# The first loads of a two-block model: order of the loads, and two opening blocks made one

### Which function is being tuned?

```python
def rms_norm(x, g, eps=NORM_EPS):
    xf = x.astype(jnp.float32)
    y = xf * lax.rsqrt(jnp.mean(xf * xf, axis=-1, keepdims=True) + eps)
    return (y * g.astype(jnp.float32)).astype(x.dtype)

def swiglu(h, w_in, w_out):
    gate, up = jnp.split(h @ w_in, 2, axis=-1)
    return (jax.nn.silu(gate) * up) @ w_out

def first_block(x, norm_ffn1, ffn1_in, ffn1_out, ...):
    for l in range(DEPTH):
        x = x + 0.5 * swiglu(rms_norm(x, norm_ffn1[l]), ffn1_in[l], ffn1_out[l])
        ...
# in second_block
        m = jax.nn.silu(c) @ mod_w[l] + mod_b[l]
        mc = jax.nn.silu(c_ctx) @ mod_w[l] + mod_b[l]
```

### Which lines change?

The two opening blocks become one, `first_stage`. SyncE asks for the conditions first, then for the residual in two transfers, one for each token half with a semaphore of its own, then for the gains and the first 512 columns of the constants (the identity matrix is in them), then for the same two weight tiles. ScalarE takes the SiLU and the squares in the same block, each when its data is there. The rest of the constants is asked for inside the first `swiglu`, after the second `side_weights` tile and before the third weight tile.

```diff
-def load_stage(k, pairs, ahead=None):
+def first_stage(k, a, lam, wts):
     nc = k.nc
+    S = k.sem
     with nc.Block() as block:
         @block.sync
         def _(sp):
-            for dst, src in pairs:
-                sp.dma_start(dst, src).then_inc(k.sem["loaded"], 16)
-            if ahead is not None:
-                preload(k, sp, ahead)
-            sp.wait_ge(k.sem["loaded"], 16 * len(pairs))
+            sp.dma_start(k.cond[:, :], a["cond_columns"]).then_inc(S["got"], 16)
+            for j in range(NT):
+                sp.dma_start(k.X[:, j, :], a["x"][0, j * P:(j + 1) * P, :]).then_inc(S[f"part_in{j}"], 16)
+            sp.dma_start(k.gains[:, :], a["gain_columns"]).then_inc(S["loaded"], 16)
+            sp.dma_start(k.C[:, 0:BANK], k.table_dram[:, 0:BANK]).then_inc(S["loaded"], 16)
+            preload(k, sp, wts)
+            sp.wait_ge(S["loaded"], 32)
+
+        @block.scalar
+        def _(act):
+            o = Ops(nc, act, False)
+            act.wait_ge(S["got"], 16)
+            o.fn(k.cond[:, :], k.cond[:, :], ACT.Silu)
+            for j in range(NT):
+                act.wait_ge(S[f"part_in{j}"], 16)
+                for half in range(2):
+                    o.fn(k.junk[:, :], k.X[:, j, half * BANK:(half + 1) * BANK], ACT.Square,
+                         total=k.squares[:, j, half:half + 1])
+
+        @block.vector
+        def _(dve):
+            for l in range(DEPTH):
+                init = 0.8 - 0.6 * math.exp(-0.3 * l)
+                nc.vector.memset(lam[:, l, 0:1], init)
+                nc.vector.memset(lam[:, l, 1:2], 1.0 - init)
     k.clear()
...
-def swiglu(k, gain, w_in, w_out, ahead, side_part):
+def swiglu(k, gain, w_in, w_out, ahead, side_part, extra=()):
...
                 sp.wait_ge(S["turned"], KC)
                 side.load(sp, 1)
+                for dst, src in extra:
+                    sp.dma_start(dst, src).then_inc(S["loaded"], 16)
                 for t in range(2, IN):
...
                 side.end(sp)
+                if extra:
+                    sp.wait_ge(S["loaded"], 16 * len(extra))
...
-    swiglu(k, gain(0), w_first, sum_weights(mat("ffn1_out"), NF, after(w_first)), w_proj, side(range(0, 12)))
+    swiglu(k, gain(0), w_first, sum_weights(mat("ffn1_out"), NF, after(w_first)), w_proj, side(range(0, 12)),
+           [(k.C[:, BANK:], k.table_dram[:, BANK:])] if l == 0 else ())
...
-        load_stage(k, [(k.C[:, :], k.table_dram), (k.cond[:, :], a["cond_columns"]), (k.gains[:, :], a["gain_columns"]), (k.X[:, :, :], a["x"][0].rearrange("(j p) d -> p j d", p=P))], w_first[0])
         with ExitStack() as c:
             lam = k.sb("lambda_table", [P, DEPTH, 2], ctx=c)
-            with nc.Block() as block:
-                @block.vector
-                def _(dve):
-                    for l in range(DEPTH):
-                        init = 0.8 - 0.6 * math.exp(-0.3 * l)
-                        nc.vector.memset(lam[:, l, 0:1], init)
-                        nc.vector.memset(lam[:, l, 1:2], 1.0 - init)
-
-                @block.scalar
-                def _(act):
-                    o = Ops(nc, act, False)
-                    square_pieces(k, act, o, None)
-                    o.fn(k.cond[:, :], k.cond[:, :], ACT.Silu)
-            k.clear()
+            first_stage(k, a, lam, w_first[0])
```

### What does the profiler show before the change?

The page is one execution under the profiler, slowest core; times in us unless marked ns, Lnnn a source line. Parts: engine busy times, 40 slices in busy tenths (PEclk is TensorE's granted clock), DMA queues, the critical chain, the costliest instruction groups (busy, mean ns, idle before and its releaser), DMA issues. The chain is left out here.

```text
span 3288.7 us, 45326 instructions
## 1 busy us (share of the span) xinstructions
PE 2873.9 (87%) x16786; PEld 1918.8 (58%) x16786; DVE 2142.2 (65%) x3990; ACT 1310.8 (40%) x2973; POOL 575.4 (17%) x516
## 2 busy tenths in 40 slices
PE   7999988899999998879988999997778789777777
PEld 5877787678787778757856765432322555233222
DVE  5755665577575576566744577777775577777774
ACT  4433432344443353054423434444443334444443
POOL 0000000000000000000000024444444034444442
PEclk9999999899999999999997999999999999999999
DMA  7745201377585530126754269999999699999997
GB/s 267 266 170 169 86 3 41 128 257 276 184 281 186 178 111 3 41 80 241 262 218 162 84 261 427 427 427 426 427 427 427 234 391 426 427 427 427 427 427 313
DMA packets 252571, 858.38 MB, mean 261 GB/s; under 512 B 15031, under 2 KB 138807, under 8 KB 179517
## 3 DMA queue, kind: packets, MB, share of 16 engines
q0 software_dynamic: 73728, 536.90, 38.8%
q1 hardware_dynamic: 178622, 318.59, 27.7%
HBM read 847.05 MB, written 8.39 MB: 260 GB/s over the span
## 5 line engine op out<-in xcount | busy, mean ns | idle before, releaser
L3206 POOL DMA_INDIRECT raw_weights<-peer_rows,expert_ids x208 | 232.8, 1119 | 2281.2 <-DVE expert_ids L148 1993.5
L447 PE MATMUL banks<-weight_parts_hi,normedT_hi 128*128 128x512 f32 (+2 forms) x1152 | 459.3, 399 | 38.0 <-DVE weight_parts_lo L1147 12.0
L3316 PE MATMUL banks<-raw_weights,diagonals 128*128 128x512 f32 x832 | 404.8, 630 | 85.2 <-ACT diagonals L181 85.0
L449 PE MATMUL banks<-weight_parts_hi,normedT_lo 128*128 128x512 f32 (+2 forms) x1152 | 448.5, 389 | 0.0
L448 PE MATMUL banks<-weight_parts_lo,normedT_hi 128*128 128x512 f32 (+2 forms) x1152 | 448.0, 389 | 0.0
L3316 PE MATMUL banks<-query_weights,diagonals 128*128 128x512 f32 x704 | 336.2, 618 | 61.2 <-ACT diagonals L181 61.1
L3316 PEld LDWEIGHTS banks<-raw_weights,diagonals 128*128 128x128 f32 x832 | 156.9, 198 | 325.1 <-ACT diagonals L181 171.9
L157 DVE CUSTOM_DVE_ANT_0 modulation<-raw_weights,normed 128x1024 f32<-128x1024 f32 x208 | 255.1, 1226 | 139.6 <-DMA raw_weights<-peer_rows,expert_ids 129.0
L3316 PE MATMUL banks<-modulation,diagonals 128*128 128x512 f32 x512 | 246.7, 619 | 58.9 <-ACT diagonals L181 58.8
L181 ACT ACTIVATE gelu<-dots 128x1 f32<-128x1 f32 x512 | 101.9, 199 | 477.5 <-DVE dots L157 476.8
L157 DVE CUSTOM_DVE_ANT_0 modulation<-query_weights,normed 128x1024 f32<-128x1024 f32 x176 | 215.7, 1226 | 112.3 <-DMA query_weights<-peer_rows,expert_ids 102.7
(11 more groups left out here) (402 smaller groups left out, 4940.1 us busy)
## 6 DMA issues: line engine op xcount, KB each, us to landing
raw_weights<-ffn_in SPq DMA_DIRECT2D x88, 1024.0 KB, 7.6
side_weights<-mod_tiles SPq DMA_DIRECT2D x48, 1024.0 KB, 5.3
raw_weights<-ffn_out SPq DMA_DIRECT2D x44, 1024.0 KB, 5.9
raw_weights<-w_in SPq DMA_DIRECT2D x28, 1024.0 KB, 5.0
query_weights<-peer_w_q SPq DMA_DIRECT2D x16, 1024.0 KB, 10.9
raw_weights<-w_in SPq DMA_DIRECT2D x10, 1536.0 KB, 6.5
raw_weights<-w_branch SPq DMA_DIRECT2D x8, 1024.0 KB, 6.9
raw_weights<-w_out SPq DMA_DIRECT2D x8, 1024.0 KB, 6.2
```

The source lines that it names most:

```text
L447: nc.tensor.matmul(out, lhs.hi, rhs.hi, start=start, stop=False)
L449: return nc.tensor.matmul(out, lhs.lo, rhs.hi, start=False, stop=stop)
L3206: nc.gpsimd.indirect_dma_start(out=ring.rows(g), out_offset=None, in_=table, in_offset=bass.IndirectOffsetOnAxis(ap=ids[:, n, t:t + 1], ax ...
L3316: last = nc.tensor.matmul(k.bank(2 * j + half), diag[:, g % DIAGS, :], ring.rows(g)[:, D + half * BANK:D + (half + 1) * BANK], start=t == ...
```

### What were the times without the change?

| what | value |
|---|---|
| time, median of 3 runs | 3282.35 us (3281.87 to 3284.14) |
| the profiled execution's own time | 3290.93 us |
| its span | 3288.7 us |
| busy share of PE, DVE, ACT, POOL | 87%, 65%, 40%, 17% |
| mean granted TensorE clock | 0.962 |
| DMA rate from 10 to 12 us | 386 GB/s |
| first `side_weights` transfer asked for | 18.54 us |
| wait of TensorE in the first pair, between 30 and 130 us | 3.0 us, once, at 41.52 us, for `weight_parts_lo` of the second tile |
| the same pair's first three casts of whole weight tiles (ScalarE) | start at 33.34, 42.38, 55.26 us |

### What happened to the run time?

About level: a run takes 0.25% less time than it did.

The changed kernel takes 3274.09 us (median of 7 runs, 3271.12 to 3284.00) against 3283.59 us for the kernel before in the same sitting (7 runs, 3281.28 to 3286.11). The ratio is 0.9975 with a 95% interval of 0.9964 to 0.9985: 8.2 us saved by the ratio, with 4.9 to 11.8 us inside the interval (the medians lie 9.5 us apart). In a second sitting it took 3276.42 us against 3285.27 us, ratio 0.9972 (0.9959 to 0.9985).

The account below looks back on a forecast made before the run. The prediction took the opening to be bound by SyncE's asking, held back by queued data, then ScalarE's part, with nothing overlapping. 6.2 + 2.9 - 0.5 = 8.6 us gained gave 3273.8 us, range 3271.0 to 3278.0 us.

Parts of the forecast that it names:

- The asking ends the first block, and ScalarE's part disappears behind it, 6.2 us: Opening before the first feed-forward pair: ScalarE's part ends before SyncE's asking for weights does, giving 18.54 - 12.34 = 6.2 us.
- Taking 1.13 MB out from ahead of the weights brings the end of the asking 2.9 us forward, to about 9 us: First block: without 1.13 MB the queue drains 2.9 us earlier at 386 GB/s; asking ends near 9 us.
- The first cast loses some 0.5 us to the landing of the first weight tile and comes at 12.0 us: Pair's start: the cast wants the first weight tile at 11.5 us, about when it lands; perhaps 0.5 us lost.
- The sum, 8.6 us, and 3273.8 us: Whole kernel: 6.2 + 2.9 - 0.5 = 8.6 us gained, 3273.8 us predicted.
- The rest of the constants delays the third weight tile by 2.9 us and TensorE does not feel it, as the slack is 4.5 us: First pair: low part ready at 50.45 us, TensorE ends the tile before at about 54.9 us; 2.9 us delay fits.
- If the asking were not shortened, 6.2 us would be left: Opening: if the smaller queue does not shorten the asking, only 6.2 us are gained: 3276.2 us, within 0.2%.
- Later blocks only shift: After the opening: later blocks only move earlier, and the opening's gain of 8.6 us reaches the end.
- The way to a slower kernel, a third and fourth tile late past the slack: First pair: late tiles and TensorE's clock falling after waits eat over 9 us, 3284 us; chance of slower 0.02.

### Why was the prediction right, and where a term was off?

The main cause: ScalarE's sums of squares and SiLU, which had a block of their own between 12.34 and 18.54 us, now run while the weights are asked for and fetched. With this merging alone, and the loads in their old order, the first product of the pair came 5.4 us earlier, and the kernel took 3280.06 us against 3285.27 us, 5.2 us less (ratio 0.9985, 0.9976 to 0.9994); a sitting before it had given 3.1 us less (0.9982 to 1.0007). The rest comes from the 1.13 MB of constants that left the way of the weights. That is worth 3.1 us at the first cast once ScalarE's part is hidden; with ScalarE's part in a block of its own, the new loads brought the first product only 1.0 us forward, and the time, 3283.77 us against 3283.47 us, could not be told from before. The changed kernel, in the sitting of the 3280.06 us, took 3276.42 us, 8.9 us less; its first product came 7.9 us earlier in the first trace (15.94 us against 23.80 us).

- *The asking ends the first block, and ScalarE's part disappears behind it, 6.2 us.* Right for the changed kernel: ScalarE ends at 8.27 us, the asking at 10.00 us. With the second weight tile asked for later, the next block started at 8.5 us, as soon as ScalarE was done, so the asking was what held it. By the Trainium skill, "ScalarE: Activation LUTs", section "What ACT_TABLE_LOAD costs", a switch to another set of functions takes 1283 ns for the load and about 1380 ns of drain. The trace agrees on the load, with 1.28 us for each of the two in ScalarE's part before; it shows no drain beside them, as the first square starts 1.29 us after the load at 12.34 us.
- *Taking 1.13 MB out from ahead of the weights brings the end of the asking 2.9 us forward, to about 9 us.* The term that was mis-sized: 1.85 us and not 2.9 us. The asking ended at 10.00 us, 1.85 us earlier (at 10.63 us in a second trace of the changed kernel), and the pair began at 10.44 us, not 9.5 us. The 1.13 MB are worth their price (they are 1129 KB of 1024 bytes, 3.0 us at 386 GB/s): with the whole table put back ahead of the weights the asking ended at 13.06 us instead of 10.00 us, and the first cast came at 15.92 us instead of 12.80 us, 3.1 us later. What failed is that the new order and cut of the loads was taken as free. With the same bytes ahead of the weights, small transfers and the residual first, the first 12 us moved 3.38 MB; with the large table first they moved 3.77 MB, and the cast came 1.1 us earlier, at 14.85 us. The asking ended at 12.15 and 12.09 us with the two blocks made one and the old order, and at 13.06 us with the same bytes in the new order. So some 0.9 us of the 3.1 us went to the new order, and 0.3 us are gone already with the blocks made one (12.15 us against 11.85 us), for a reason that the traces don't show. The kernel before moved 50 GB/s in the first 2 us and then 305, 358 and 418 GB/s in steps of 2 us, the changed one 4, 287, 311 and 361 GB/s. Whether the order or the residual in two transfers costs this stays open, as no run parted them.
- *The first cast loses some 0.5 us to the landing of the first weight tile and comes at 12.0 us.* Right in kind, it waits 0.27 us for the weights; late in time, 12.80 us, for the reason above. The prediction had the tile arrive at about 11.5 us or a little after; it landed at 12.8 us, only 1.7 us earlier than before. This landing is now the limit: starting the pair's block 1.9 us sooner moved the first product from 15.94 to 16.15 us, which is no gain.
- *The sum, 8.6 us, and 3273.8 us.* The first product came 7.9 us earlier in one trace (6.2 us of ScalarE's part, 1.9 us of asking, less 0.2 us) and 7.1 us in another. The measured median, 3274.09 us, lies 0.3 us from the forecast, but that is partly luck: the opening gave 0.7 us less than the sum, the median for before had moved up by 1.2 us in the new sitting, and the spread of single runs (3271 to 3284 us) is larger than the miss.
- *The rest of the constants delays the third weight tile by 2.9 us and TensorE does not feel it, as the slack is 4.5 us.* Right: ScalarE's wait for that tile grew from 3.40 to 6.10 us, and TensorE had the same single wait of 3.0 us, on the tile before.
- *If the asking were not shortened, 6.2 us would be left.* Too high. With the constants whole and ahead, other ends take over. In the old order it is ScalarE, kept waiting by the residual behind the constants (5.4 and 5.9 us left at the first product); in the new order it is the asking, which ends at 13.06 us, and the first weight tile, which lands at 15.9 us instead of 14.5 us (4.7 us left).
- *Later blocks only shift.* Not contradicted by the times: merging alone timed 3.1 and 5.2 us against 5.4 and 5.9 us in its openings, the whole table ahead of the weights 5.0 us against 4.7 us, and the changed kernel 9.5 and 8.9 us against 7.9 and 7.1 us. In single traces the lead wanders: 7.9 us at the first product, 8.1 us at 1815 us, 11.0 us at 2605 us (2605.3 us before, 2594.3 us after, for the last matmul of one line). Whether the changed kernel gains more than its opening does stays open: its medians say 1.6 to 1.8 us more, but the interval of the ratio (0.9964 to 0.9985, or 4.9 to 11.8 us) holds both.
- *The way to a slower kernel, a third and fourth tile late past the slack.* It did not come: 1.8 us of slack were left.

### What carries over to other kernels?

At the start of a kernel, write down for each block which of three things ends it: the asking for transfers, the landing of data, or an engine's work; a stage that only needs early data belongs under the asking and the landing, not behind them. Before moving a load out of the way, look for the next limit behind it (here the first weight tile, 0.3 us away), for that caps the gain. A load can be moved to a later place at no cost when the wait it lengthens has slack at the engine that bounds the stage, and the slack is read from when that engine would next need the data, not from how long another engine waits for it. A gain of 0.2% needs the opening's trace as well as the times, as single runs of this kernel spread by as much as 0.5%.

### What did the runs show of the hardware?

- Asking for a transfer is not of constant cost. In the kernel before, the first weight transfer of 1 MB took 0.47 us to ask for, the next three 2.26, 3.63 and 2.57 us, while later pairs took about 1.0 us for two. With 1.13 MB less ahead the second took 0.61 us instead of 2.26 us. So data still queued holds SyncE up, and with it the block's end.
- A small transfer waits its turn: the conditions, 8 KB, landed 5.5 us after they were asked for behind the 1385 KB of constants, and after 1.6 us at the front. The Trainium skill, "DMA: Bandwidth & Descriptors", section "Queues, rings and completion order", says that each DMA engine consumes descriptors in ring order; the trace agrees, by those 5.5 and 1.6 us.
- The order of functions decided a table load: squares and then SiLU needed two loads (at 12.34 and 16.78 us), SiLU and then squares only one (at 2.40 us). That is 1.28 us less of ScalarE, off the path here.
- TensorE's granted clock falls to its lower level, 1.2 GHz (0.50 in the rows, from 35 to 38 us of the changed kernel), for some microseconds after some waits. Single matmuls took 0.63 us there instead of 0.39 us. It did not follow every such wait: with the two blocks made one and the loads in their old order, one trace has the same wait of 3.0 us on the second tile and a clock of 1.00 from 30 to 70 us, and the other has 0.81 from 38 to 43 us. So two traces differ by such stretches too; how much of the wandering lead is due to them was not measured. The stretch from 33 to 38 us of the changed kernel (busy us and count of PE, PEld, DVE, ACT and POOL, then granted clock, DMA share and GB/s):

```profile
33.00:38.00 5.00, 4.33 (x13) 3.36 (x14) 4.01 (x7) 0.78 (x1) 0.00 (x0) 0.68 1.09 384
```
